# The weighted expert results are added to the residual rows in DRAM by the scatter, and the pairs of experts are taken in turn from four groups

## The diff under test

The scatter no longer copies unweighted rows to `s_ys`. The rows are multiplied by their gates when they leave PSUM, and the scatter adds them in DRAM to the residual row of the token (`compute_op=ALU.add`, on `h1` in the first layer and `h3` in the second). For that the gates are worked out before the first pair instead of at the second, and brought into the order of the slots by 36 small matmuls (32 in the second layer) (`gates_by_slot`). Position p of the order now holds expert `8 * (p % 4) + p // 4` and its partner 32 further on, so that four neighbouring positions are of different groups and share no token. `s_ys`, the passes that combined it with the residual and the store of the combined rows are gone; the stages behind read the finished rows. The loop for tokens beyond an expert's 64 is changed in the same way and has no round here.

```diff
@@ table(q), first layer's and second layer's table of slots
-                                      chosen[:, place_of[j], c, PAIRS_M * half:PAIRS_M * half + PAIRS_M],
+                                      by_turn(chosen[:, place_of[j], c, PAIRS_M * half:PAIRS_M * half + PAIRS_M]),
...
@@ new function
+def by_turn(a):
+    return a.rearrange("p (g e) -> p e g", g=GROUPS // 2)
...
@@ expert_loads
+    first_of = lambda p: EXPERTS // GROUPS * (p % (GROUPS // 2)) + p // (GROUPS // 2)
...
     def gates_in(sp, slot, p, loaded):
-        sp.dma_start(flat(slot[0]), flat(wg_d[p])).then_inc(loaded, 16)
+        sp.dma_start(flat(slot[0]), flat(wg_d[first_of(p)])).then_inc(loaded, 16)
...
@@ experts
+        weighed, gates_placed, gates_out = (ph.sem(n) for n in ("weighed", "gates_placed", "gates_out"))
+        hn_dram, rows_dram = D["hn"], after.h_in
+        by_rank = over[:].rearrange("p e s -> p (e s)").rearrange("p (b r) -> p b r", r=CAP)
+        NHOT = EXPERTS * PER_EXPERT_SPILL // CAP
...
-        def y_first(b):
-            return nc.scalar.copy(ysb[:, b, 0:512], y_ps[:, 0])
-
-        def y_second(b):
-            return nc.vector.tensor_copy(ysb[:, b, 512:], y_ps[:, 1])
+        def y_first(b, weight):
+            return nc.scalar.activation(ysb[:, b, 0:512], y_ps[:, 0], ACT.Copy, scale=weight)
+
+        def y_second(b, weight):
+            return nc.vector.tensor_scalar(ysb[:, b, 512:], y_ps[:, 1], weight, None, ALU.mult)
...
+        def gates_by_rank(dve, v):
+            for n in range(2 * TT):
+                t, c = n // 2, n % 2
+                if n >= NHOT:
+                    dve.wait_ge(gates_placed, n - NHOT + 1)
+                v.hold(nc.vector.tensor_scalar(by_rank[:, n % NHOT], row[:], rk[:, t, c:c + 1], gate[:, t, c:c + 1],
+                                               ALU.is_equal, ALU.mult))
+                v.wait()
+                dve.sem_inc(weighed, 1)
+
+        def gates_by_slot(pe):
+            for n in range(2 * TT):
+                t, c = n // 2, n % 2
+                pe.wait_ge(weighed, n + 1)
+                for half in range(2):
+                    slots = slice(CAP * half, CAP * half + CAP)
+                    last = nc.tensor.matmul(y_ps[slots, 1, 0:PAIRS_M], by_rank[:, n % NHOT],
+                                            by_turn(chosen[:, t, c, PAIRS_M * half:PAIRS_M * half + PAIRS_M]),
+                                            start=(n == 0), stop=(n == 2 * TT - 1))
+                last.then_inc(gates_placed, 1)
...
@@ the pool engine's program in experts
                 def scatter(p):
-                    g.indirect_dma_start(y_rows[:, :], bass.IndirectOffsetOnAxis(ap=queue[:, 1, p:p + 1], axis=0),
-                                         ysb[:, p % 2], None, bounds_check=2 * T - 1,
-                                         oob_is_err=False).then_inc(y_stored[p % 2], 16)
+                    g.indirect_dma_start(rows_dram[:, :], bass.IndirectOffsetOnAxis(ap=queue[:, 0, p:p + 1], axis=0),
+                                         ysb[:, p % 2], None, bounds_check=tokens - 1,
+                                         oob_is_err=False, compute_op=ALU.add).then_inc(y_stored[p % 2], 16)
...
@@ TensorE
+                    pe.wait_ge(gates_out, 1)
...
+                    if p == 0:
+                        gates_by_slot(pe)
...
@@ ScalarE
                 def y_half(p):
+                    if p == 0:
+                        act.wait_ge(gates_out, 1)
                     if p >= 2:
                         act.wait_ge(y_stored[p % 2], 16 * (p // 2))
                     act.wait_ge(m["y_done"], p + 1)
-                    y_first(p % 2).then_inc(m["y_out"], 1)
-
+                    y_first(p % 2, slot_gate[:, p:p + 1]).then_inc(m["y_out"], 1)
+
+                nc.scalar.activation(gdiff[:], gdiff[:], ACT.Exp).then_inc(gate_exp, 1)
+                nc.scalar.activation(ed[:], ed[:], ACT.Exp).then_inc(gate_exp, 1)
                 rows_out(0)
...
-                    if p == 1:
-                        nc.scalar.activation(gdiff[:], gdiff[:], ACT.Exp).then_inc(gate_exp, 1)
-                        nc.scalar.activation(ed[:], ed[:], ACT.Exp).then_inc(gate_exp, 1)
...
@@ VectorE
                 rows_out(0)
+                gates(dve, v)
+                gates_by_rank(dve, v)
...
-                    if p == 1:
-                        gates(dve, v)
+                    if p == 0:
+                        dve.wait_ge(gates_placed, 2 * TT)
+                        nc.vector.tensor_copy(slot_gate[:], y_ps[:, 1, 0:PAIRS_M]).then_inc(gates_out, 1)
+                        dve.wait_ge(gates_out, 1)
...
-def gathered_sum(nc, v, y, gate, h, out, t):
-
-    v(nc.vector.scalar_tensor_tensor(out=out, in0=y[:, 0:DM], scalar=gate[:, t, 0:1], in1=h, op0=ALU.mult, op1=ALU.add))
-    v(nc.vector.scalar_tensor_tensor(out=out, in0=y[:, DM:], scalar=gate[:, t, 1:2], in1=out, op0=ALU.mult, op1=ALU.add))
...
@@ LatentLoads
     def rows(self, sp):
-        for t in range(self.NBUF):
-            self.rows_in(sp, t)
-            if t + 1 < self.NBUF:
-                self.residual_in(sp, t + 1)
-
-    def residual_in(self, sp, t):
-        b = t % self.NBUF
-        sp.dma_start(self.hb[:, b], self.h_in[P * t:P * t + P]).then_inc(self.h_loaded[b], 16)
...
@@ latents (before: combine_and_latents)
-                for t in range(TT):
-                    pool.wait_ge(made, t + 1)
-                    pool.dma_start(h_out[P * t:P * t + P], ho[:, t % NOUT]).then_inc(stored[t % NOUT], 16)
...
-                    act.wait_ge(made, t + 1)
+                    act.wait_ge(h_loaded[t], 16)
-                    nc.scalar.activation(sq[:], ho[:, t % NOUT], ACT.Square, accum_out=ss[:, b:b + 1]).then_inc(squared, 1)
+                    nc.scalar.activation(sq[:], hb[:, t], ACT.Square, accum_out=ss[:, b:b + 1]).then_inc(squared, 1)
...
@@ FinalLoads
         sp.dma_start(self.gb[:], self.D["final_norm_g_2"].partition_broadcast(P)).then_inc(self.g_loaded, 16)
+
+    def rows(self, sp):
         for t in range(self.TT):
-            self.residual_in(sp, t)
-
-    def rows(self, sp):
-        for t in range(self.NBUF):
-            self.rows_in(sp, t)
-
-    def residual_in(self, sp, t):
-        sp.dma_start(self.hb[:, t], self.h_in[P * t:P * t + P]).then_inc(self.h_loaded[t], 16)
+            sp.dma_start(self.hb[:, t], self.h_in[P * t:P * t + P]).then_inc(self.h_loaded[t], 16)
...
@@ normed_out (before: combine_out)
+                for t in range(TT):
+                    sp.wait_ge(scaled, t + 1)
+                    sp.dma_start(D["out"][P * t:P * t + P], hb[:, t]).then_inc(out_stored, 16)
...
+                for t in range(TT):
+                    act.wait_ge(h_loaded[t], 16)
+                    nc.scalar.activation(sq[:], hb[:, t], ACT.Square, accum_out=ss[:, t:t + 1]).then_inc(squared, 1)
+                    act.wait_ge(squared, t + 1)
+                    nc.scalar.activation(rt[:, t:t + 1], ss[:, t:t + 1], ACT.Sqrt, scale=1.0 / DM,
                                          bias=eps[:]).then_inc(rooted, 1)
...
+                    dve.wait_ge(rooted, t + 1)
+                    v(nc.vector.reciprocal(rs[:, t:t + 1], rt[:, t:t + 1]))
+                    nc.vector.scalar_tensor_tensor(out=hb[:, t], in0=hb[:, t], scalar=rs[:, t:t + 1], in1=gb[:],
                                                    op0=ALU.mult, op1=ALU.mult).then_inc(scaled, 1)
...
-            out1 = OutLoads(nc, b1, D, 1, D["w_o_2"], D["h2"][META:META + SEQ])
+            out1 = OutLoads(nc, b1, D, 1, D["w_o_2"], D["h1"][META:META + SEQ])
```

More of the change, by code:

```diff
@@ L3204, in experts @@
         sp_none = ph.sb("sp_none", [P, SPILL_PAIRS])
+        hot_g = ph.sb("hot_g", [P, 2, CAP])
+        slot_gate = ph.sb("slot_gate", [P, PAIRS_M])
+        spill_gate = ph.sb("spill_gate", [P, SPILL_PAIRS + 1])
+        gate_now = ph.sb("gate_now", [P, 1])
+        half_off = ph.sb("half_off", [P, 2], I32)
         x_ps = ph.ps("x_ps", [P, 2, 512])
@@ L3230, in spill_gather, with spill_scatter, spill_gate_in @@
             pool.sem_clear(s["in_ready"])
[L3232 to L3238, removed]
+        def spill_scatter(pool, b, s, pair, at):
+            for half in range(2):
+                pool.sem_inc(s["out_ready"], 1)
+                nc.gpsimd.tensor_tensor(ib[:, b, 1:2], queue[:, 0, bass.ds(pair, 1)], half_off[:, half:half + 1], ALU.add
+                                        ).then_inc(s["out_ready"], 1)
+                pool.wait_ge(s["out_ready"], 2)
+                nc.gpsimd.indirect_dma_start(rows_dram[:, :], bass.IndirectOffsetOnAxis(ap=ib[:, b, 1:2], axis=0), ysb[:, b],
+                                             None, bounds_check=tokens - 1, oob_is_err=False, compute_op=ALU.add
+                                             ).then_inc(s["y_stored"], 16)
+                pool.sem_clear(s["out_ready"])
+                pool.wait_ge(s["y_stored"], 32 * at + 16 * half + 16)
+        def spill_gate_in(pool, at):
```

(71 more changed lines are left out.)

148 lines of the change are left out of this document (36 added, 112 removed).

## The computation

```python
def hier_moe(hn, w_grp, w_exp, w_gate, w_up, w_down):
    bsz, t, d = hn.shape
    n = bsz * t
    xf = hn.reshape(n, d)
    g_logits = (xf @ w_grp).astype(jnp.float32)
    p_grp = jax.nn.softmax(g_logits, axis=-1)
    grp = jnp.argmax(g_logits, axis=-1).astype(jnp.int32)
    p_g = jnp.max(p_grp, axis=-1, keepdims=True)
    e_logits = (xf @ w_exp).astype(jnp.float32).reshape(n, N_GROUPS, EXPERTS_PER_GROUP)
    e_in = jnp.einsum('ng,nge->ne', jax.nn.one_hot(grp, N_GROUPS, dtype=jnp.float32), e_logits)
    top_p, top_i = lax.top_k(jax.nn.softmax(e_in, axis=-1), TOP_K_IN_GROUP)
    gate = p_g * top_p / jnp.sum(top_p, axis=-1, keepdims=True)
    expert = grp[:, None] * EXPERTS_PER_GROUP + top_i.astype(jnp.int32)
    a = n * TOP_K_IN_GROUP
    e_a = expert.reshape(a)
    w_a = gate.reshape(a).astype(hn.dtype)
    tok_a = jnp.repeat(jnp.arange(n, dtype=jnp.int32), TOP_K_IN_GROUP)
    counts = jax.ops.segment_sum(jnp.ones((a,), jnp.int32), e_a, num_segments=N_EXPERTS)
    padded = ((counts + EXPERT_BLOCK - 1) // EXPERT_BLOCK) * EXPERT_BLOCK
    pad_end = jnp.cumsum(padded)
    pad_start = pad_end - padded
    start = jnp.cumsum(counts) - counts
    order = jnp.argsort(e_a)
    e_s = e_a[order]
    dest = pad_start[e_s] + jnp.arange(a, dtype=jnp.int32) - start[e_s]
    n_blocks = (a + N_EXPERTS * (EXPERT_BLOCK - 1) + EXPERT_BLOCK - 1) // EXPERT_BLOCK
    p_slots = n_blocks * EXPERT_BLOCK
    slot_tok = jnp.full((p_slots,), n, jnp.int32).at[dest].set(tok_a[order])
    slot_w = jnp.zeros((p_slots,), hn.dtype).at[dest].set(w_a[order])
    blk_expert = jnp.minimum(jnp.searchsorted(pad_end, jnp.arange(n_blocks, dtype=jnp.int32) * EXPERT_BLOCK,
                                              side='right'), N_EXPERTS - 1).astype(jnp.int32)
    x_pad = jnp.concatenate([xf, jnp.zeros((1, d), xf.dtype)], axis=0)
    xs = x_pad[slot_tok].reshape(n_blocks, EXPERT_BLOCK, d)
    def expert_block(args):
        xb, e = args
        hh = jax.nn.silu(xb @ w_gate[e]) * (xb @ w_up[e])
        return hh @ w_down[e]
    ys = lax.map(expert_block, (xs, blk_expert)).reshape(p_slots, d)
    y = jnp.zeros((n + 1, d), ys.dtype).at[slot_tok].add(ys * slot_w[:, None])[:n]
    return y.reshape(bsz, t, d)

# in second_block:
    for i in range(DEPTH_2):
        if i < N_A_LAYERS:
            h = h + short_conv_mixer(rmsnorm(h, norm_mix_g[i]), conv_w_in[i], conv_w[i], conv_w_out[i])
        else:
            if shared is None:
                shared = shared_kv_side(h, kv_norm_g, w_dkv, ckv_norm_g, w_ukv, cos, sin)
            j = i - N_A_LAYERS
            k_nope, k_rope, v = shared
            h = h + mla_mixer(rmsnorm(h, norm_mix_g[i]), w_dq[j], cq_norm_g[j], w_uq[j], w_o[j],
                              k_nope, k_rope, v, cos, sin)
        h = h + hier_moe(rmsnorm(h, norm_ffn_g[i]), w_grp[i], w_exp[i], w_gate[i], w_up[i], w_down[i])
    return rmsnorm(h, final_norm_g)[:, N_META:]
```

## The kernel as it stood

| | |
|---|---|
| Time, median of 3 runs | 2762.22 us (2761.85 to 2762.86) |
| Span of the profiled execution | 2760.1 us |
| PE busy | 2466.4 us (89%) |
| DVE busy | 1066.0 us (39%) |
| ACT busy | 541.8 us (20%) |
| POOL busy | 342.3 us (12%) |
| DMA | 566.06 MB, mean 205 GB/s |

### Profiler output for the unedited kernel

The page is one execution under the profiler, slowest core; times in us unless marked ns, Lnnn a source line. Parts: engine busy times, 40 slices in busy tenths (PEclk is TensorE's granted clock), DMA queues, the critical chain, the costliest instruction groups (busy, mean ns, idle before and its releaser), DMA issues. The chain is left out here.

```text
span 2760.1 us, 39501 instructions
## 1 busy us (share of the span) xinstructions
PE 2466.4 (89%) x16330; PEld 1535.8 (56%) x16330; DVE 1066.0 (39%) x2180; ACT 541.8 (20%) x1226; POOL 342.3 (12%) x365
## 2 busy tenths in 40 slices
PE   9999988898999998987777899999999989777776
PEld 5444567547888655554444455766674555444443
DVE  3473654666555653211111154445545431111113
ACT  1312455210000011111111141322331111111112
POOL 3321002400000211111111100000003111111110
PEclk9999999999999999999999999999999999999998
DMA  3111010230113136999999970000113499999998
GB/s 118 35 38 53 5 48 5 79 114 34 43 46 119 71 135 246 420 424 425 425 425 426 405 304 24 17 25 8 52 45 137 159 401 425 425 425 426 425 424 341
DMA packets 88726, 566.06 MB, mean 205 GB/s; under 512 B 19408, under 2 KB 19568, under 8 KB 59344
## 3 DMA queue, kind: packets, MB, share of 16 engines
q1 hardware_dynamic: 63504, 506.86, 45.1%
q0 software_dynamic: 20144, 38.79, 3.7%
q10 hardware_dynamic: 4896, 17.83, 1.6%
HBM read 529.06 MB, written 65.01 MB: 215 GB/s over the span
## 5 line engine op out<-in xcount | busy, mean ns | idle before, releaser
L3249 PE MATMUL ex__h_ps<-all__arena,ex__xT 128*64 128x256 f32 x3392 | 406.8, 395 | 108.1 <-DMA all__arena<-in_w_up_t 84.0
L3249 PEld LDWEIGHTS ex__h_ps<-all__arena,ex__xT 128*64 128x64 f32 x3392 | 249.7, 142 | 277.2 <-DMA all__arena<-in_w_up_t 123.3
L3300 DVE COPY ex__ysb<-ex__y_ps 128x512 f32<-128x512 f32 x64 | 44.3, 692 | 493.0 <-PE ex__y_ps L3269 483.0
L3269 PE MATMUL ex__y_ps<-b__w,ex__hT 128*64 128x512 f32 x640 | 146.8, 600 | 27.7 <-issue 27.7
L3429 POOL DMA_INDIRECT b__rows<-s_hn,mo__queue x60 | 60.6, 1010 | 746.0 <-PE ex__x_ps L3242 746.0
L3291 DVE TENSOR_TENSOR ex__hs<-ex__sg,ex__h_ps 128x256 f32<-128x256 f32 x64 | 27.0, 421 | 305.4 <-PE ex__h_ps L3249 305.4
L2534 PE MATMUL cm__acc<-all__arena,cw__w 128*128 128x260 f32 x576 | 136.0, 386 | 2.6 <-PEq L84 2.3
L2534 PE MATMUL cm__acc<-all__arena,cm__sums 128*128 128x260 f32 x576 | 134.3, 383 | 0.0
L2534 PEld LDWEIGHTS cm__acc<-all__arena,cw__w 128*128 128x128 f32 x576 | 110.4, 192 | 20.4 <-issue 3.3
L2534 PEld LDWEIGHTS cm__acc<-all__arena,cm__sums 128*128 128x128 f32 x576 | 109.5, 190 | 17.2 <-issue 0.3
L3282 ACT COPY ex__xT<-ex__x_ps 128x512 f32<-128x512 f32 x64 | 37.4, 585 | 381.0 <-PE ex__x_ps L3242 381.0
(11 more groups left out here) (550 smaller groups left out, 4111.2 us busy)
## 6 DMA issues: line engine op xcount, KB each, us to landing
all__arena<-in_w_up_t SPq DMA_DIRECT2D x62, 2048.0 KB, 44.1
all__arena<-in_w_gate_t SPq DMA_DIRECT2D x40, 2048.0 KB, 43.2
b__w<-in_w_down_t SPq DMA_DIRECT2D x40, 2048.0 KB, 44.6
mo__wx<-in_w_gate_t SPq DMA_DIRECT2D x22, 2048.0 KB, 44.0
all__arena<-in_w_down_t SPq DMA_DIRECT2D x22, 1024.0 KB, 38.8
mo__wx<-in_w_down_t SPq DMA_DIRECT2D x20, 1024.0 KB, 44.2
all__arena<-s_ys SPq DMA_DIRECT2D x15, 1024.0 KB, 11.3
cw__w<-in_conv_w_in_t SPq DMA_DIRECT2D x24, 512.0 KB, 4.5
```

The lines of the kernel that those rows point to most:

```text
L3249: last = nc.tensor.matmul(h_ps[half, c, DE * b:DE * b + DE], xT[:, b, k, half], slots[c][:, n, k], start=(k == 0), stop=(k == KT - 1))
L3269: last = nc.tensor.matmul(y_ps[half, c], hT[:, b, k, half], rows[k][:, n, 512 * c:512 * c + 512], start=(k == 0), stop=(k == 1))
L3300: return nc.vector.tensor_copy(ysb[:, b, 512:], y_ps[:, 1])
```

## Measured

| | before | after |
|---|---|---|
| Time, median | 2762.03 us (2761.08 to 2762.86, 4 runs) | 2798.43 us (2797.59 to 2799.85, 4 runs) |
| Span of the profiled execution | 2760.1 us | 2797.0 us |
| DMA bytes | 566.06 MB | 544.48 MB |
| PE busy | 2466.4 us | 2465.4 us |
| Software queue: MB, share of the engines | 38.79, 3.7% | 34.09, 4.8% |

What follows compares the result with a forecast made beforehand. The prediction took full DMA engines to bound both expert stages. Its terms, +44 (add) - 10 (end) - 4 (between layers) + 4 (gates), gave +34 us, shaded a little lower to 2792 us, range 2747 to 2835.

Steps and rivals of the forecast that it cites:

- the sign: Whole kernel: the change makes it slower, chance 0.72; faster 0.22, within 0.2% 0.06.
- DMA bounds both expert stages: Both expert stages: DMA engines always busy (share 1.00, 417 to 421 GB/s), PE 82%; bytes added by scatters lengthen the stage.
- The add costs as much engine time again as the write, 22 us a stage, 44 in all: Expert-stage scatters: reading the old row adds 4.3% to some 515 us of each stage, 22 us a layer, 44 in all.
- The order of the pairs changes nothing: Expert stages: the new order of the pairs changes no bytes.
- The gates at the first pair cost 2 us a layer: First pair of each layer: Exp and Silu table loads and 36 small matmuls cost 2 us more a layer.
- The end gains 9 to 10 us: 11 from the bytes, less 2 for the slower last scatter: Kernel end: 4.2 MB less at about 380 GB/s saves 11 us, minus 2 for a slower last scatter.
- Between the layers 4 us are gained: Between the layers: first tile comes without its two passes and with half the load, about 4 us gained; PE paces the rest.
- the price of the add might be too high: Sum of the terms: +34 us is taken a little lower, to about 2792 us, as the add's estimate may be high.

## Looking back

### Why the prediction was right, and where it was not

The main cause of the slowdown is the add in the scatter. With the same kernel writing its rows in place of adding them, the time was 2754.2 us against 2798.4: the add costs 44.2 us, and everything else in the change together gains 8.7 us against the kernel before (2762.9 us beside it). The forecast was 2792 us; it had the sign and the main term right and missed by 6 us, and one of its steps, the gain between the layers, failed.

**DMA bounds both expert stages.** Held. The engines were full before and after (share 1.00), the rate fell from 419 to 400 GB/s in the first stage, and over 300 us the weights cost 0.784% of the engines a MB in both, so what was missing was what the scatters took.

**The add costs as much engine time again as the write, 22 us a stage, 44 in all.** Held, and close: against the same kernel writing its rows the stages were longer by 20.7 and 21.8 us. Over these stages, the stretch between them and the end the add comes to 48.1 us, of which the whole time shows 44.2, as the part ahead of the first stage, alike in both kernels, happened to be 3.7 us longer in the writing one. The software queue, which carries the gathers and scatters, took 12.8% of the engines over 300 us where it took 9.0%, for the same kind of transfers. In the packet records a row of 4 KB takes 159 ns to write and 327 ns to add (medians), a half row 85 and 176 ns: 2.1 times either way. That the price goes roughly by the byte shows in the time too: half rows added instead of written cost 18.6 us. So does that it is one more write's worth: with half rows added the stages take as long as with whole rows written (496.7 and 496.9 us against 497.8 and 496.9). The Trainium skill, "Collectives: The Full Stack", section "The bandwidth ceiling: the fold count and why AG ≠ RS ≠ AR", says of the transfers of a collective that an add in the DMA engine reads two sources for each write and therefore runs at half the rate, measured there as 1.93. This case's 2.1 a packet (1.9 by the queue's shares, 8.0% for whole rows added and an estimated 4.2% for them written) is near it, on another path. What no run here shows is the read itself: the trace counts 512.16 MB read from HBM with the add and without it, so if the old row is read, it is not in these bytes. That the time goes to this read, and not to the arithmetic, stays an inference.

**The order of the pairs changes nothing.** Held: alone in the kernel before it gave 2761.9 us, ratio 1.0 (0.9991 to 1.001).

**The gates at the first pair cost 2 us a layer.** About half: with the add taken out, the stages, with the early gates, the weighting and the new order in them, were 0.9 and 1.0 us longer than before. That the stage absorbs the rest, as it waits for weights anyway, was not tried by itself.

**The end gains 9 to 10 us: 11 from the bytes, less 2 for the slower last scatter.** It gained 12.4: 44.1 us from the last scatter to the end before, 31.7 after. The first term held: from the issue of the loads behind the scatter to the end it took 37.5 us before and 25.6 after, 11.9 us less. The second did not. The add does delay the loads: they are issued 2.8 us after the last scatter when it writes and 6.1 us when it adds. But in the kernel before the writing scatter was slow too, and its loads were issued only 6.6 us after it. It landed in 6.5 us there and in 2.7 us in the changed kernel without the add. In those 6.6 us of the kernel before the queue of the plain loads still moved 0.81 MB beside the scatter's 0.27; in the changed kernel without the add no plain load was left in that time. That they held the scatter up is argued, not tried. So what the forecast took for a loss of 2 us came out as a gain of 0.5.

**Between the layers 4 us are gained.** This step failed: the stretch became 6.0 us longer, 10 us off. The forecast counted on the first tile coming sooner, without its two passes and with half the load. These were indeed off the way: the tile is scaled 3.9 us after the stage begins in place of 6.8. But the stage begins 11.7 us after the last scatter in place of 7.8, because the adding scatter lands later and because SyncE now issues nine loads in 4.5 us ahead of it in place of five in 2.5. And the scaled tile then waits 3.3 us for 12 products with which TensorE fills the start of the stage: they take 6.58 us (granted clock 0.62) in place of 4.14 (granted clock 1.00). In the kernel before the tile came after them, so that their length did not count; the kernel before with only the order of the pairs changed, where they took 5.52 us, was not slower. By the turning of the first tile 4.2 of the 6.0 us are lost; another 1.2 are lost 100 us later in 36 products behind a second pause of TensorE (18.67 us in place of 17.46, granted clock 0.84 and 0.90; with only the order changed they took 18.05), and 0.6 are not placed. Of the 6.0 us the add has 2.7: with the scatter writing the stretch is still 3.3 us longer than before. With six of the nine loads moved into the stage 4.8 us came back. The prediction priced the work that was removed, and put at nothing the issue of the loads that take its place ahead of the stage, the later landing, and the products that the tile has to wait for.

The terms added up to 34 us, and the forecast of 2792 took 4 of them off again, as the price of the add might be too high; 36.4 were measured, and the price was not too high, so that this step made the forecast worse. The sum itself came out near by luck, as its errors cancel: 10 us too little between the layers, against 2 to 3 us too little gained at the end and 3 to 4 us too much for the stages (44.4 measured, of 48 with the gates); 1.2 us are the part ahead of the stages, which differs from run to run. The add, the term that decides the sign, was right by itself.

### What to carry to other kernels

Before moving an add into a DMA, ask what bounds the stage that issues it: where the DMA engines are full, 16.9 MB added in place of written cost 44 us, 2.6 us a MB, more than all the rest of the change gained (about 9 us). Where the DMA engines had little else to do, behind the last scatter of each layer, what the add cost was its later landing, 2.7 and 3.0 us; a whole kernel of that kind was not tried. And when loads are pulled ahead of a stage, count their issue time: with nine loads there the stage began 5.8 us after the first was issued, with three of them 2.6 us. Work taken off a path also shows what was hidden beside it: here 12 filling products, whose length now counts.

### What the hardware showed that was not expected

- GpSimd needs 1.58 us to issue an adding scatter and 1.00 us for a writing one (mean over 64, whole rows). With half rows the adding one still takes 1.58 us and the writing one 1.02 us, so this does not go by the bytes. It is hidden in these stages: half rows added at 1.58 us and whole rows written at 1.00 us give the same length of the stage.
- The landing time of a scatter in the full stage says little on its cost: 14.8 us before, 15.5 after (median over 300 us), for about twice the engine time a packet (159 and 327 ns).
- The last scatter of the kernel, with the engines nearly idle, shows a larger ratio than those in the full stage. Over the last 32 us the software queue, which then carries this one scatter, took 6.6% of the engines for 0.27 MB, about 2.1 us; written, it took 2.2% of 29.6 us for 0.25 MB, about 0.65 us. That is three times, against two in the full stage. The typical packet is no slower there: the median is 327 ns, as in the stage, but the mean is 485 ns, as a few packets take up to 1.5 us. Why they do was not tried.
